# Attention entered head by head: first scores ahead of the last rotary turn

### What does this kernel compute?

```python
def apply_axial_rope(x, cos, sin):
    xr = x.reshape(*x.shape[:-1], 2, ROPE_AXIS_DIM)
    x1, x2 = jnp.split(xr, 2, axis=-1)
    rot = jnp.concatenate([-x2, x1], axis=-1)
    return (xr * cos[None, :, None, None] + rot * sin[None, :, None, None]).reshape(x.shape)

def block(qi):                                   # 128 queries, 4 heads, 2 maps
    s = jnp.einsum('bqhmd,bkhmd->bhmqk', qi, k) * scale
    p = jax.nn.softmax(s, axis=-1)
    a = p[:, :, 0] - lam * p[:, :, 1]
    return jnp.einsum('bhqk,bkhv->bqhv', a, v)
# then: subln, Fourier mix, w_out, hierarchical MoE (32 experts), second block
```

### What was edited?

TensorE's rotation of block n - 1 stands directly behind the projection of block n, ahead of its context part, and writes bank 6 or 7 in place of 2 or 3. The wait for all turned blocks is replaced by waits inside `scores` for the head at hand, and the first scores wait besides for ScalarE's last read of banks 0 and 1. The rotation of the eighth block stands behind the scores of step 0, and VectorE's part of it behind the maxima of step 0. The load of `gfb` near the end signals another semaphore.

```diff
--- before.py
+++ after.py
@@ -523,7 +523,7 @@
                 for u in range(2):
                     load_expert(2 * i + u, 6 * i + (B_MOE - RING - 2 + 3 * u), 3 - 3 * u)
             sp.wait_ge(sem("kept_used"), 3)
-            sp.dma_start(gfb, a["g_final"].rearrange("(o n) -> o n", o=1).to_broadcast([P, D])).then_inc(sem("gfb_in"), 16)
+            sp.dma_start(gfb, a["g_final"].rearrange("(o n) -> o n", o=1).to_broadcast([P, D])).then_inc(sem("kept_in"), 16)
 
             sp.wait_ge(sem("vector_step"), VECTOR_STEP["flag"] + 1)
             more = sp.value_load(flag[0:1, 0:1], min_val=0, max_val=1)
@@ -1146,7 +1146,7 @@
                 pe.wait_ge(sem("mixf"), 3 * H)
                 if n >= 2:
                     pe.wait_ge(sem("rotary_q"), 4 * (n - 1))
-                pe.matmul(bank(2 + n % 2), ROT, qraw[:, n % 2, :], start=True, stop=True).then_inc(sem("rotary_mm"), 1)
+                pe.matmul(bank(6 + n % 2), ROT, qraw[:, n % 2, :], start=True, stop=True).then_inc(sem("rotary_mm"), 1)
 
             for n in range(2 * H):
                 blk = B_Q if n < H else B_K
@@ -1159,24 +1159,24 @@
                 for k in range(KD):
                     mm = pe.matmul(bank(n % 2), block(blk)[:, k, c * P:(c + 1) * P], hT[:, k, :], start=k == 0, stop=k == KD - 1)
                 mm.then_inc(sem("qk_mm" if n != H - 1 else "blocks_used"), 1)
+                if n >= 1:
+                    rotate(n - 1)
                 if n >= H:
                     if n >= H + 2:
                         pe.wait_ge(sem("kc"), 2 * (n - H - 1))
                     for k in range(KD):
                         mm = pe.matmul(bank(4 + n % 2, CTX), block(blk)[:, k, c * P:(c + 1) * P], hcT[:, k, :], start=k == 0, stop=k == KD - 1)
                     mm.then_inc(sem("kc_mm" if n < 2 * H - 1 else "blocks_used"), 1)
-                if n >= 1:
-                    rotate(n - 1)
-            rotate(2 * H - 1)
-
-            pe.wait_ge(sem("rotary_q"), 8 * H)
-            pe.wait_ge(sem("kc"), 2 * H)
 
             def scores(i):
                 h, q = divmod(i, NT)
+                pe.wait_ge(sem("rotary_q"), 4 * (H + h + 1))
+                pe.wait_ge(sem("kc"), 2 * (h + 1))
                 for m in range(2):
                     if i >= 1:
                         pe.wait_ge(sem("exps"), 2 * (i - 1) + m + 1)
+                    else:
+                        pe.wait_ge(sem("qraw"), 2 * H)
                     for z in range(2):
                         o = slice(HD * z, HD * z + HD)
                         pe.matmul(bank(2 * m + z, NKEY // 2), qd[o, h, m, q * P:(q + 1) * P], kd[o, h, m, :], start=True, stop=True)\
@@ -1209,6 +1209,7 @@
 
             pe.wait_ge(sem("mod_rows"), 3)
             scores(0)
+            rotate(2 * H - 1)
             scores(1)
             for i in range(H * NT):
                 if i + 2 < H * NT:
@@ -1693,12 +1694,13 @@
                 nc.vector.tensor_tensor(mix_fou[:, g, S - 1:S // 2:-1], cosines[:, 1:S // 2], sines[:, 1:S // 2], ALU.subtract).then_inc(sem("mixf"), 1)
 
             dve.wait_ge(sem("mixf"), 3 * H)
-            for n in range(2 * H):
+            def rotary(n):
+
                 dve.wait_ge(sem("qraw"), n + 1)
                 dve.wait_ge(sem("more_tables_in"), 48)
                 nc.vector.tensor_tensor(qcos, qraw[:, n % 2, :], rope[:, 0, :], ALU.mult).then_inc(sem("qcos"), 1)
                 dve.wait_ge(sem("rotary_mm"), n + 1)
-                link(nc.vector.tensor_tensor(bank(2 + n % 2), bank(2 + n % 2), rope[:, 1, :], ALU.mult))
+                link(nc.vector.tensor_tensor(bank(6 + n % 2), bank(6 + n % 2), rope[:, 1, :], ALU.mult))
                 for m in range(2):
                     o = slice(HD * m, HD * (m + 1))
                     for z in range(2):
@@ -1709,8 +1711,11 @@
                             keys, dst = slice(0, NKEY // 2 - CTX), kd[z_, n - H, m, CTX:]
                         else:
                             keys, dst = slice(NKEY // 2 - CTX, S), kd[z_, n - H, m, :]
-                        nc.vector.tensor_tensor(dst, ps[o, 2 + n % 2, keys], qcos[o, keys], ALU.add).then_inc(sem("rotary_q"), 1)
+                        nc.vector.tensor_tensor(dst, ps[o, 6 + n % 2, keys], qcos[o, keys], ALU.add).then_inc(sem("rotary_q"), 1)
                 dve.wait_ge(sem("rotary_q"), 4 * (n + 1))
+
+            for n in range(2 * H - 1):
+                rotary(n)
 
             dve.wait_ge(sem("more_tables_in"), 48)
             link(nc.vector.tensor_scalar(gsub8, gsub, 1.0 - LAMBDA_INIT, None, ALU.mult))
@@ -1750,6 +1755,7 @@
                 nc.vector.tensor_scalar(mix_att[:, h, :], bank(6 + h % 2), gsub8, None, ALU.mult).then_inc(sem("mixa"), 1)
 
             maxima(0)
+            rotary(2 * H - 1)
             maxima(1)
             for i in range(H * NT):
                 scales(i)
@@ -1948,7 +1954,7 @@
             dve.wait_ge(sem("tensor_step"), TENSOR_STEP["stage_turned"] + 1)
             nc.vector.tensor_copy(small[:, 200:256], ps[:, 7, 0:56]).then_inc(sem("vector_step"), 1)
 
-            dve.wait_ge(sem("gfb_in"), 16)
+            dve.wait_ge(sem("kept_in"), 64)
             for q in range(NT):
                 dve.wait_ge(sem(f"y_in_{q}"), 16)
                 y0, y1 = ygo[:, q, 0, :], ygo[:, q, 1, :]
```

### Where does the old version spend its time?

One profiled execution on the slowest core, in us unless ns is written; L12 is line 12 of the kernel. 1 busy time (PEld: TensorE's weight loads), 2 busy tenths in 40 slices (PEclk: granted clock), 3 DMA queues, 4 the chain that ended last, 5 costly groups with the idle time before them and its releaser, 6 DMA issues.

```text
span 1582.1 us, 16363 instructions
## 1 busy us (share of the span) xinstructions
PE 1379.1 (87%) x6439; PEld 766.5 (48%) x6439; DVE 452.2 (29%) x815; ACT 330.8 (21%) x677; POOL 165.0 (10%) x265
## 2 busy tenths in 40 slices
PE   3899998888687878988787659999999999999998
PEld 0445455634454444554344334454445486774443
DVE  1300337723411111211111160214442356332211
ACT  2110015602000000000000041243454422111211
POOL 0000000010411111121111110010101022100000
PEclk9999997999699999999999879999999999999999
DMA  8764301013799999999999551211011101003000
GB/s 350 318 266 171 148 25 82 1 47 120 232 386 427 426 425 426 421 425 425 427 425 428 237 232 53 87 74 46 8 54 58 48 1 54 1 1 132 28 13 40
DMA packets 31142, 299.43 MB, mean 189 GB/s; under 512 B 8828, under 2 KB 9524, under 8 KB 13300
## 3 DMA queue, kind: packets, MB, share of 16 engines
q1 hardware_dynamic: 19440, 275.26, 42.6%
q0 software_dynamic: 6304, 12.68, 2.1%
q10 hardware_dynamic: 5348, 10.80, 1.8%
HBM read 294.97 MB, written 13.18 MB: 195 GB/s over the span
## 4 chain that ended last, share of the span: by engine, by line
PE 68%; DMA 19%; DVE 7%; ACT 3%; issue 2%; POOL 1%; POOLq 0%; SPq 0%; DVEq 0%; ACTq 0%
DMA ring<-in_w_up 16%; PE ps L1362 13%; PE ps L1271 9%; PE ps L1249 4%; PE ps L1626 3%; PE ps L1367 3%; PE ps L1160 3%; PE ps L1126 3%; PE ps L1461 3%; PE ps L1283 2%; PE ps L1412 2%; PE ps L1598 2%; PE ps L1104 2%; PE ps L1067 2%; DMA ring<-in_w_ada 1%
## 5 line engine op out<-in xcount | busy, mean ns | idle before, releaser
L1271 PE MATMUL ps<-ring,arena 128*64 128x256 f32 x1984 | 239.4, 403 | 55.0 <-DMA ring<-in_w_up 52.9
L1271 PEld LDWEIGHTS ps<-ring,arena 128*64 128x64 f32 x1984 | 157.8, 146 | 148.2 <-issue 94.0
L1362 PE MATMUL ps<-arena,ring 128*128 128x512 f32 x512 | 222.9, 592 | 1.6 <-ACT arena L906 1.6
L1362 PEld LDWEIGHTS ps<-arena,ring 128*128 128x128 f32 x512 | 97.2, 190 | 123.9 <-issue 122.0
L1283 PE MATMUL ps<-ring,arena 128*64 128x512 f32 x496 | 115.2, 605 | 24.4 <-issue 24.4
L859 ACT ACTIVATE arena<-ps 128x256 f32<-128x256 f32 x32 | 12.3, 385 | 430.9 <-PE ps L1271 430.9
L1283 PEld LDWEIGHTS ps<-ring,arena 128*64 128x64 f32 x496 | 39.6, 138 | 80.2 <-issue 80.2
L1875 DVE TENSOR_TENSOR arena<-arena,ps 128x256 f32<-128x256 f32 x32 | 13.5, 421 | 211.2 <-ACT arena L863 211.2
L611 POOL DMA_INDIRECT experts_results<-arena x34 | 34.5, 1014 | 366.1 <-DVE arena L1886 365.5
L1249 PE MATMUL ps<-ring,arena 128*128 128x512 f32 x128 | 59.0, 622 | 0.8 <-DVE arena L1750 0.8
L1886 DVE TENSOR_TENSOR arena<-ps,arena 128x512 f32<-128x512 f32 x32 | 22.1, 691 | 124.7 <-PE ps L1283 124.7
(11 more groups left out here) (349 smaller groups left out, 1772.3 us busy)
## 6 DMA issues: line engine op xcount, KB each, us to landing
ring<-in_w_gate SPq DMA_DIRECT2D x31, 2048.0 KB, 21.0
ring<-in_w_up SPq DMA_DIRECT2D x31, 2048.0 KB, 22.4
ring<-in_w_down SPq DMA_DIRECT2D x31, 2048.0 KB, 22.4
ring<-in_w_in SPq DMA_DIRECT2D x16, 2048.0 KB, 7.7
ring<-in_w_ada SPq DMA_DIRECT2D x12, 2048.0 KB, 15.2
ring<-in_w_out SPq DMA_DIRECT2D x4, 2048.0 KB, 8.6
arena<-experts_results POOLq DMA_DIRECT2D x4, 1024.0 KB, 8.4
arena<-in_x ACTq DMA_DIRECT2D x2, 1024.0 KB, 23.3
```

The costliest lines, as they stand in the source:

```text
L1271: mm = pe.matmul(ps[64 * c:64 * c + 64, b, 0:256], xeT[:, u, k % 4, 64 * (k // 4):64 * (k // 4) + 64], w[:, k, 256 * c:256 * c + 256], sta ...
L1362: mm = pe.matmul(bank(b), w[:, k, c * P:(c + 1) * P], h3T[:, k, :], start=k == 0, stop=k == KD - 1)
```

### How long did it take before?

| what | value |
|---|---|
| time, median of 3 runs | 1581.72 us (1580.71 to 1582.37) |
| profiled execution: its time / its span | 1583.82 us / 1582.1 us |
| PE busy over the span | 1379.1 us (87%) |
| DVE, ACT, POOL busy | 452.2, 330.8, 165.0 us |
| mean granted TensorE clock | 0.955 |
| DVE in one turn (L1699, L1701, four L1712) | 0.69 + 0.70 + 1.78 us |
| DMA queue's wait for PE L1249 / L1166 to free slots | 153.1 us / 44.4 us |
| PE's waits for the DMA of in_w_up at L1271 (MoE) | 52.9 us |

### What happened to the run time?

The edit hardly moved the run time (-0.32%).

The changed kernel took 1577.29 us (median of 6 runs, 1574.89 to 1579.38) against 1582.01 us before (6 runs). The ratio is 0.9968, 95% interval 0.9955 to 0.9981: faster by 0.32%, 3.0 to 7.1 us. The profiled execution's span is 1575.4 us against 1582.1 us.

The account below looks back on a forecast made before the run. The attention entry was taken as bound by a chain: TensorE's last projections and rotations, VectorE's turn of two blocks, then the scores. Order 4.0 us plus clock 1.4 us gave 5.4 us, all reaching the end: 1576.3 us, range 1573.6 to 1580.0.

Parts of the forecast that it names:

- The order's term: Attention entry: first scores start 5.65 us earlier, 1.65 go to the moved turn, so step 1's maxima come 4.0 us earlier.
- The step: Attention entry: maxima of step 1 start at 241.9 in place of 245.90, 4.0 us earlier; the clock comes on top.
- the moved turn: VectorE's turn of the eighth block, now behind step 0's maxima: 3.25 us, until 241.9; takes 1.65 of 5.65 us won.
- the clock's term: Attention entry: a TensorE clock that stays high gives 2 to 3 us; somewhat over half taken, 1.4 us.
- The whole gain reaches the end: Behind the attention: TensorE frees ring slots, expert loads move with it, so all 5.4 us should reach the end.
- The strongest way to the other side: Steady attention steps: clock falls later, low for 17 us, costs up to 8.5 us; time 1583.2 us; slower 0.05.

### Why was the prediction right in its total, and wrong in two of its terms?

The forecast was 1576.3 us, 5.4 us faster: 4.0 us from the order, 1.4 us from the clock, all of it kept to the end. Measured were 4.7 us by medians in one series and 6.6 us in another, intervals 3.0 to 7.1 and 4.9 to 9.3 us.

**The main cause, shown.** In the old order TensorE ended the projections, stood idle for 5.02 us while VectorE turned two blocks, and then began the scores. That cost twice: the wait itself, and a TensorE clock that fell to half for 13.7 to 17.1 us. From the first projection matmul of the block (L1104) to the last weighted difference of the attention on VectorE (L1736) the kernel before took 255.46 us and the changed one 248.35 us, 7.1 us less (6.0 us against a second profile of before). The parts were measured with fillers, matmuls in the idle stretch whose result nobody reads. With them the clock stayed at 1.00 through the entry, and the old order needs 251.02 us and the new one 247.01 us: 4.0 us for the order. The low clock costs the old order another 4.4 us (3.3 us in the second profile) and the new order 1.3 us: 3.1 us (2.0 us) for the clock.

**The order's term, 4.0 us: right.** The step said that the second row maxima come 4.0 us earlier by the order, and the clock's gain comes on top. They came 5.63 us earlier (187.74 us behind the first projection matmul, against 193.37), and that holds both. With fillers in both orders they start at 187.75 and 191.89 us, 4.1 us apart, and the end of the attention is 4.0 us apart. Moving the turn of block 6 ahead of the context part, letting the scores in at once, and paying VectorE's turn of the last block later (3.1 us, forecast 3.25) all happened as described. Two small misses cancel: with fillers in both, the scores start 5.9 us earlier (forecast 5.65), and 1.8 us of it goes to the moved turn (forecast 1.65). The 4.04 us from the start of the scores to the end of their maxima were read at the low clock; at the high clock it is 2.91 us (232.79 to 235.70). That 1.1 us belongs to the clock's term. With the rotation put back behind the context part, but the early scores kept, the second maxima came 1.75 us later in the trace, so VectorE's freedom at that moment is a part of the gain; the whole time of that kernel, 1576.25 us against 1577.29 us with the whole change, doesn't show it.

**The clock's term, 1.4 us: too small.** The forecast put a clock that stays high at 2 to 3 us, from two groups of scores and one of transposes, and took half. Both sizes were off. In the old order four groups of scores ran at the low clock, at 240.25, 244.12, 247.93 and last here:

```profile
253.48 2.93 PE L1182 MATMUL ps<-arena 64*128 64x384 f32 x8 [1.14 <-ACT arena L801]
```

The low clock cost 4.4 or 3.3 us there, which only the run with the idle stretch filled could show. In the new order it did fall, at 240.6, 2.9 us behind the last matmul, but came back after 3.4 us. It hit one group of scores (2.93 us in place of 1.71) and a part of the transposes behind it (0.99 us in place of 0.87), together 1.34 us, and the end of the attention came later by all of that (248.35 against 247.01 us). Measured: 3.1 or 2.0 us won. The Trainium skill describes this pattern in "TensorE: Matmul & The Clock Gate", section "HAM oscillation — how this bites in real kernels": waits between short groups of matmuls, there for DMA, put the array back to its half-rate clock, and the next group starts slow. This case's traces agree in kind, with waits for VectorE: the clock fell in the idle stretch of 5.02 us, and the eight score matmuls behind it took 2.93 us in place of 1.67.

**"The whole gain reaches the end": not borne out in the profiles.** From the output projection to the end the changed kernel took 1262.5 and 1262.8 us, the one before 1260.6 and 1260.9 us, 1.9 us less. Up to the first projections of the second block, through the experts, nothing was lost: 612.6 and 611.8 us in the changed kernel, 612.3 and 612.5 us before. Behind them the chains of waits say where. In one profile a group of eight matmuls of the second block met a low clock, 5.13 us in place of 3.43 us; here the changed kernel, then the one before:

```profile
1240.71 5.13 PE ps L1458 x8
```

```profile
1249.06 3.43 PE ps L1457 x8
```

In the other profile of the changed kernel the first 128 projections of the second block started at a clock still low, 57.86 us, where before they took 55.17 us:

```profile
924.52 57.86 PE ps L1363 x128
```

```profile
933.78 55.17 PE ps L1362 x128
```

Two different places, neither touched by the change. The kernel before with nothing but the rotation moved ahead and into banks 6 and 7 met such a dip as well, in the same 128 projections:

```profile
926.71 56.87 PE ps L1362 x128
```

In the changed kernel with fillers the stretch from the output projection to the end took only 1257.9 us. So it is no work that the change adds. Nor does the other semaphore of `gfb` show: from the first matmul of L1626 to the end it is 62.6 us before and 62.5 us after. Whether such dips are chance, or come more often because everything stands some us earlier, stays open.

**The strongest way to the other side,** a low clock as long as before but in the steady steps, did not come: the clock was low for 3.4 us in both profiles.

The total was right because two misses had opposite signs: the clock gave 0.6 to 1.7 us more than forecast, and about 1.9 us went in later stages in the profiles. That they cancel so nearly is luck. How the gain of the medians splits isn't shown, as each part was read from one or two executions.

### What carries over to other kernels?

A wait of some microseconds of TensorE ahead of a latency-bound entry costs twice, by itself and by the clock of what follows; look at the granted clock in 1 us windows before summing durations, and don't reuse a duration read at the low clock for an order in which the clock will be high. Before changing the order, fill the idle stretch with matmuls that nobody reads: that one run prices the clock's share (here 4.4 us of trace), and the same fillers in the new order give the order's share. When the gain is a fraction of a per cent, measure the stage between two marks in the trace: the mark itself lay at 50.7 to 52.5 us in the eight profiles, and the part behind the stage took 1257.9 to 1262.8 us. Put the second mark ahead of the next place where the clock may fall; one that lay behind it made the price of the low clock 0.5 us too small here.

### What did the runs show of the hardware that I had not expected?

- The low clock isn't of one length: behind the same idle stretch of 5.0 us it lasted 17.1 and 13.7 us in two executions, 10.2 us with the rotation moved ahead alone, where TensorE was idle for 2.6 us, and 3.4 us where it fell in the middle of the entry.
- The moment of the fall varies as well. It came 4.1 and 3.7 us behind the last matmul in the kernel before, and 2.9 us behind it in the changed one, while with three fillers in that gap the clock stayed at 1.00. Ahead of the output projection, with the same idle stretch of 4.0 us, it came 2.1 us behind the last matmul in the old order with fillers, and 4.9 us behind the last one ahead of that stretch in the changed kernel, when TensorE was at work again.
- Adding work made the kernel faster: five unused matmuls, 4.46 us of TensorE time, shortened the stage by 4.4 us and the whole time by 0.5 to 4.1 us.
